# A quarter of an expert table's low parts made by the vector engine between its routing steps, with the scalar engine's first 52 blocks written out

## The edit

VectorE makes the low part of the fourth block of each ring turn for the first 12 turns (blocks 3, 7, ..., 47), at four places of each token tile's routing; GpSimd makes the other three. A new semaphore, `u_lo_shared`, counts the low parts of VectorE, and SyncE, ScalarE and TensorE wait on it for these blocks. ScalarE's loop over the first 52 blocks becomes straight code; TensorE's covers 48 blocks and the other 4 are written out. The diff is cut to its core.

```diff
+SHARED = 12
...
                 sp.wait_ge(S["wq_lo_made"], HC - RING + b + 1)
                 sp.dma_start(ring[:, s * D:(s + 1) * D], experts_u[b]).then_inc(w_loaded[s], 16)
 
-            with sp.Fori(1, NK // RING) as i:
+            with sp.Fori(1, SHARED + 1) as i:
                 for k in range(RING):
                     s = (U_SLOT + k) % RING
-                    sp.wait_ge(S["u_lo_made"], 2 + i * RING + k - RING + 1)
+                    if k < RING - 1:
+                        sp.wait_ge(S["u_lo_made"], 2 + (i - 1) * (RING - 1) + k + 1)
+                    else:
+                        sp.wait_ge(S["u_lo_shared"], i)
+                    sp.dma_start(ring[:, s * D:(s + 1) * D], experts_u[i * RING + k]).then_inc(w_loaded[s], 16)
+            with sp.Fori(SHARED + 1, NK // RING) as i:
+                for k in range(RING):
+                    s = (U_SLOT + k) % RING
+                    sp.wait_ge(S["u_lo_made"], 2 - SHARED + i * RING + k - RING + 1)
                     sp.dma_start(ring[:, s * D:(s + 1) * D], experts_u[i * RING + k]).then_inc(w_loaded[s], 16)
             for b in range(RING):
                 s = (U_SLOT + b) % RING
-                sp.wait_ge(S["u_lo_made"], 2 + NK - RING + b + 1)
+                sp.wait_ge(S["u_lo_made"], 2 - SHARED + NK - RING + b + 1)
                 sp.dma_start(ring[:, s * D:(s + 1) * D], experts_v[b]).then_inc(w_loaded[s], 16)
             with sp.Fori(1, NK // RING) as i:
                 for k in range(RING):
...
                 pool.wait_ge(S["tiles_done"], WQ_AT + HC - 4 + k + 1)
                 wq_low(HC // 4 - 1, k + 2)
             pool.sem_inc(S["u_lo_made"], 2)
-            with pool.Fori(0, NK // RING) as i:
+            def u_low(i, k):
+                raw, _, _ = expert_tile(i, k)
+                pool.wait_ge(S["u_hi_made"], i * RING + k + 1)
+
+                pool.wait_ge(S["u_done"], i * RING + k + 1)
+                pool.tensor_tensor(halves_of(w_lo, k, D), raw, halves_of(w_hi, k, D), ALU.subtract)\
+                    .then_inc(S["u_lo_made"], 1)
+
+            with pool.Fori(0, SHARED) as i:
+                for k in range(RING - 1):
+                    u_low(i, k)
+            with pool.Fori(SHARED, NK // RING) as i:
                 for k in range(RING):
-                    raw, _, _ = expert_tile(i, k)
-                    pool.wait_ge(S["u_hi_made"], i * RING + k + 1)
-
-                    pool.wait_ge(S["u_done"], i * RING + k + 1)
-                    pool.tensor_tensor(halves_of(w_lo, k, D), raw, halves_of(w_hi, k, D), ALU.subtract)\
-                        .then_inc(S["u_lo_made"], 1)
+                    u_low(i, k)
 
             pool.wait_ge(S["u_done"], 2 + NK)
             for k in range(DC):
...
                 act.wait_ge(sem, count)
 
                 act.wait_ge(S["u_hi_used"], i * RING + k + 1)
-                act.wait_ge(S["u_lo_made"], i * RING + k + 1)
+                before = i * RING + k - 2
+                if before >= 0 and before < SHARED * RING and before % RING == RING - 1:
+                    act.wait_ge(S["u_lo_shared"], before // RING + 1)
+                elif before >= 0:
+                    act.wait_ge(S["u_lo_made"], 2 + before - min(before // RING, SHARED) + 1)
                 act.activation(halves_of(w_hi, k, D), raw, ACT.Copy).then_inc(S["u_hi_made"], 1)
 
             def gelu(i, k):
...
             high_part(0, 1)
             act.sem_inc(S["gelu_done"], 4)
             act.sem_inc(S["samp_kept"], 4)
-            with act.Fori(0, BEFORE_ROUTES // RING) as i:
-                for k in range(RING):
-                    high_part(i, k + 2)
-                    gelu(i, k)
+            for b in range(BEFORE_ROUTES):
+                high_part((b + 2) // RING, (b + 2) % RING)
+                gelu(b // RING, b % RING)
 
             high_part(BEFORE_ROUTES // RING, 2)
             act.wait_ge(S["route_ready"], 1)
...
             chain.settle()
 
 
+            def shared_low(n):
+                k = RING - 1
+                raw, _, _ = expert_tile(n, k)
+                dve.wait_ge(S["u_hi_made"], n * RING + k + 1)
+                dve.wait_ge(S["u_done"], n * RING + k + 1)
+                dve.tensor_tensor(halves_of(w_lo, k, D), raw, halves_of(w_hi, k, D), ALU.subtract)\
+                    .then_inc(S["u_lo_shared"], 1)
+
             for n, (_, r) in enumerate(TOKEN_TILES):
+                shared_low(4 * n)
                 chain(dve.tensor_copy(route_idxf[0:r, n], route_idx[0:r, n]))
                 halves = route_val[0:r, n].rearrange("p (h c) k -> p h c k", c=2)
                 first = halves[:, :, 0, :].unsqueeze(3).to_broadcast([r, 8, TOP, TOP])
...
+                    if hp == 2:
+                        shared_low(4 * n + 1)
+                    if hp == 6:
+                        shared_low(4 * n + 2)
 
                 for op, arg, c2, dst in ((ALU.logical_shift_right, 4, 0, first_id), (ALU.bitwise_and, 15, 1, second_id)):
                     chain(dve.tensor_single_scalar(pos_part[0:r, :], top_pos[0:r, :], arg, op))
...
                     chain(dve.tensor_tensor(oh4, oh4, ids.unsqueeze(2).to_broadcast([r, 8, TOP, TOP]), ALU.mult))
                     chain(dve.tensor_reduce(dst[0:r, n, :], oh, AX.X, ALU.add))
+                    if c2 == 0:
+                        shared_low(4 * n + 3)
 
                 chain(dve.tensor_copy(denom[0:r, n, :], best[:, :, 0]))
                 chain(dve.tensor_tensor(best, best, denom[0:r, n, :].unsqueeze(2).to_broadcast([r, 8, TOP]), ALU.subtract))
...
                 sub_scores(3)
 
 
-            def u_block(i, k):
+            def u_block(i, k, shared=False):
                 out, hi, lo = psum[:, 4 + k, :], halves_of(w_hi, k, D), halves_of(w_lo, k, D)
                 pe.wait_ge(S["u_hi_made"], i * RING + k + 1)
                 pe.wait_ge(S["samp_kept"], i * RING + k + 1)
...
                     pe.matmul(out[:, 0:WIDE], part(hi, c, P), h_hi[:, at:at + WIDE], start=(c == 0), stop=False)
                     last = pe.matmul(out[:, 0:TP], part(hi, c, P), h_lo[:, at:at + TP], start=False, stop=False)
                 last.then_inc(S["u_hi_used"], 1)
-                pe.wait_ge(S["u_lo_made"], 2 + i * RING + k + 1)
+                if shared and k == RING - 1:
+                    pe.wait_ge(S["u_lo_shared"], i + 1)
+                elif shared:
+                    pe.wait_ge(S["u_lo_made"], 2 + i * (RING - 1) + k + 1)
+                else:
+                    pe.wait_ge(S["u_lo_made"], 2 - SHARED + i * RING + k + 1)
                 for c in range(DC):
                     last = pe.matmul(out[:, 0:T], part(lo, c, P), token_part(h_hi, c), start=False, stop=(c == DC - 1))
                 last.then_inc(S["u_done"], 1)
 
             pe.wait_ge(S["h_lo_made"], DC // 2 + 1)
-            with pe.Fori(0, BEFORE_ROUTES // RING) as i:
+            with pe.Fori(0, SHARED) as i:
                 for k in range(RING):
                     pe.wait_ge(S["gelu_done"], i * RING + k + 1)
-                    u_block(i, k)
+                    u_block(i, k, shared=True)
+            for b in range(SHARED * RING, BEFORE_ROUTES):
+                pe.wait_ge(S["gelu_done"], b + 1)
+                u_block(b // RING, b % RING)
 
             def slot_columns(n, src):
                 for g, (t0, r) in enumerate(TOKEN_TILES):
```

More of the change, by code:

```diff
@@ L138, in build_program @@
             ln_odd q_evac score_filled score_free wq_hi_made wq_lo_made h_hi_made h_lo_made u_hi_made
-            u_hi_used u_lo_made u_done gelu_done route_ready route_exp gates_normed route_filled
+            u_hi_used u_lo_made u_lo_shared u_done gelu_done route_ready route_exp gates_normed route_filled
             route_copied iota_placed rows_ready g_filled g_copied g_applied gelu_kept gelu_back cells_made samp_kept h_restored
@@ L867, in _ @@
                     act.wait_ge(S["u_hi_used"], 2 + NK - 1 + k)
-                    act.wait_ge(S["u_lo_made"], 2 + NK - 1 + k)
+                    act.wait_ge(S["u_lo_made"], 2 - SHARED + NK - 1 + k)
                 v_high(0, k)
```

## What the kernel has to compute

```python
q = (t @ wq).reshape(T, PEER_HEADS, 2, PEER_QD // 2)
s = jnp.einsum('thcd,hcnd->thcn', q, sub_keys)
sv, si = lax.top_k(s, PEER_TOPK)
cand = sv[..., 0, :, None] + sv[..., 1, None, :]
cand_id = si[..., 0, :, None] * PEER_NKEYS + si[..., 1, None, :]
top_s, top_c = lax.top_k(cand.reshape(T, PEER_HEADS, -1), PEER_TOPK)
experts = jnp.take_along_axis(cand_id.reshape(T, PEER_HEADS, -1), top_c, axis=-1)
g = jax.nn.softmax(top_s, axis=-1)
...
pre = jnp.einsum('cd,chkd->chk', xb, u_tab[eb])
act = jax.nn.gelu(pre, approximate=False) * gw
return jnp.einsum('chk,chkd->cd', act, v_tab[eb])
```

## The kernel as it stood

| what | before |
|---|---|
| time, median of 3 runs | 1203.47 us (1202.66 to 1206.82) |
| profiled execution: its time, its span | 1202.06 us, 1200.4 us |
| TensorE (PE) busy | 1135.0 us (95%) |
| VectorE (DVE) busy | 823.3 us (69%) |
| ScalarE (ACT) busy | 538.0 us (45%) |
| GpSimd (POOL) busy | 457.7 us (38%) |
| low parts of this table on GpSimd, from 374 to 820 us | 128 of them, 335.4 us |
| share of the chain that ended last: PE, issue, POOL, DVE | 80%, 7%, 5%, 5% |

### One profiled run, no edit

The page is one execution under the profiler, slowest core; times in us unless marked ns, Lnnn a source line. Parts: engine busy times, 40 slices in busy tenths (PEclk is TensorE's granted clock), DMA queues, the critical chain, the costliest instruction groups (busy, mean ns, idle before and its releaser), DMA issues.

```text
span 1200.4 us, 22934 instructions
## 1 busy us (share of the span) xinstructions
PE 1135.0 (95%) x7693; PEld 1027.9 (86%) x7693; DVE 823.3 (69%) x1825; ACT 538.0 (45%) x959; POOL 457.7 (38%) x243
## 2 busy tenths in 40 slices
PE   7998897898799999999999999999999999999997
PEld 7997675588699998989999999998888888878886
DVE  4446926556699999965666677745666668657666
ACT  4334335333335766765444444443333334334433
POOL 1010325042467999996666666665000003000000
PEclk9999998999899999999999999999999999999998
DMA  6773577335143454444443333344555558445552
GB/s 242 257 278 151 172 247 272 107 105 175 54 140 126 172 175 151 173 166 142 138 140 140 139 133 133 138 150 162 194 193 193 193 192 325 168 156 188 181 193 88
DMA packets 55824, 205.39 MB, mean 171 GB/s; under 512 B 6336, under 2 KB 6336, under 8 KB 55392
## 3 DMA queue, kind: packets, MB, share of 16 engines
q1 hardware_dynamic: 48960, 177.30, 42.7%
q0 software_dynamic: 6528, 27.20, 6.7%
q10 hardware_dynamic: 288, 0.31, 0.1%
HBM read 201.41 MB, written 3.38 MB: 171 GB/s over the span
## 4 chain that ended last, share of the span: by engine, by line
PE 80%; issue 7%; POOL 5%; DVE 5%; ACT 2%; DMA 1%; POOLq 0%; DVEq 0%; ACTq 0%
PE psum L1875 29%; PE psum L1819 9%; PE psum L1814 9%; PE psum L1815 8%; PE psum L1548 5%; PE psum L1849 5%; PE psum L1549 4%; PE psum L1552 4%; POOL w_lo L588 4%; PE psum L1793 1%; PE psum L1751 1%; PE psum L1747 1%; DMA arena<-k_cache_dram 1%; PE psum L1748 1%; PE psum L1532 1%
## 5 line engine op out<-in xcount | busy, mean ns | idle before, releaser
L588 POOL TENSOR_TENSOR w_lo<-ring,w_hi 128x1024 fp32r<-128x1024 f32 x128 | 335.4, 2628 | 115.6 <-ACT w_hi L812 115.3
L1814 PE MATMUL psum<-h_hi,w_hi 128*128 128x272 f32 x1024 | 261.6, 294 | 0.0
L1815 PE MATMUL psum<-h_lo,w_hi 128*128 128x256 f32 x1024 | 255.0, 281 | 0.0
L863 ACT ACTIVATE w_hi<-ring 128x1024 fp32r<-128x1024 f32 x128 | 135.6, 1061 | 215.9 <-PE psum L1875 208.2
L812 ACT ACTIVATE w_hi<-ring 128x1024 fp32r<-128x1024 f32 x128 | 135.5, 1059 | 165.5 <-PE psum L1815 130.6
L1814 PEld LDWEIGHTS psum<-h_hi,w_hi 128*128 128x128 f32 x1024 | 192.8, 188 | 0.3 <-issue 0.2
L1815 PEld LDWEIGHTS psum<-h_lo,w_hi 128*128 128x128 f32 x1024 | 192.9, 188 | 0.0
L1875 PE MATMUL psum<-w_hi,cells_hi 128*128 128x512 f32 x512 | 159.7, 393 | 2.7 <-ACT w_hi L863 2.7
L1407 DVE TENSOR_TENSOR w_lo<-ring,w_hi 128x1024 fp32r<-128x1024 f32 x128 | 157.1, 1227 | 2.8 <-ACT w_hi L863 2.8
L1875 PE MATMUL psum<-w_hi,cells_lo 128*128 128x512 f32 x512 | 158.5, 391 | 0.0
L1819 PE MATMUL psum<-h_hi,w_lo 128*128 128x264 f32 x1024 | 147.2, 286 | 8.8 <-POOL w_lo L588 8.7
(11 more groups left out here) (300 smaller groups left out, 1796.9 us busy)
## 6 DMA issues: line engine op xcount, KB each, us to landing
ring<-experts_u_dram SPq DMA_DIRECT2D x128, 512.0 KB, 3.2
ring<-experts_v_dram SPq DMA_DIRECT2D x128, 512.0 KB, 3.2
ring<-weights_dram SPq DMA_DIRECT2D x78, 512.0 KB, 3.5
arena<-k_cache_dram POOLq DMA_DIRECT2D x16, 576.0 KB, 6.0
arena<-v_cache_dram POOLq DMA_DIRECT2D x16, 512.0 KB, 7.6
kv_out_dram<-arena POOLq DMA_DIRECT2D x1, 2244.0 KB, 8.6
arena<-alibi_dram POOLq DMA_DIRECT2D x1, 1664.0 KB, 8.6
xt<-x_t_dram SPq DMA_DIRECT2D x2, 528.0 KB, 6.0
```

The source lines that it names most:

```text
L588: pool.tensor_tensor(halves_of(w_lo, k, D), raw, halves_of(w_hi, k, D), ALU.subtract)\
L863: act.activation(halves_of(w_hi, k, D), raw, ACT.Copy).then_inc(S["v_hi_made"], 1)
L1814: pe.matmul(out[:, 0:WIDE], part(hi, c, P), h_hi[:, at:at + WIDE], start=(c == 0), stop=False)
L1815: last = pe.matmul(out[:, 0:TP], part(hi, c, P), h_lo[:, at:at + TP], start=False, stop=False)
```

## Forecast, written ahead of the run

The prediction took TensorE as only partly the bound, slowed by GpSimd's low parts in the look-ups; its possible 9.6 us gain would be taken back by VectorE's longer routing, leaving about +2 us: 1205 us, range 1195 to 1212 us.

## On the chip

The edit saved 0.59% of the run time.

The changed kernel takes 1199.18 us (median of 20 runs, 1194.48 to 1202.27); the kernel before, over 20 runs, 1206.31 us (1201.6 to 1210.61). The ratio is 0.9941, 95% interval 0.9929 to 0.9954: about 7.1 us faster. The profiled execution took 1195.77 us, its span is 1194.1 us.

What follows compares the result with a forecast made beforehand.

Steps and rivals of the forecast that it cites:

- the forecast of no change: Whole kernel: about +2 us remains, 1205 us; chance of a time within 0.3% put at 0.36.
- what bounded the stage, and how much lay there: One-hot look-ups: GpSimd's low parts slow TensorE, 3.2 us per token tile, so at most about 9.6 us to win.
- what 12 low parts cost VectorE: VectorE's routing: 12 low parts of 1.23 us, 14.7 us, plus some 12 us waiting for GpSimd's running low parts.
- The sum: VectorE's routing: 14.7 + 12 - 12 - 12.9, ending about 2 us behind the point where ScalarE takes it up now.
- how much less VectorE's own steps would wait: VectorE's routing: its own steps wait less beside three GpSimd low parts than beside four, estimated at 11 to 13 us.
- its 12.9 us of slack: VectorE's routing: 12.93 us to spare before the exponentials, predicted to be more than used up.
- the table loads lie off the path: ScalarE: table loads that straight code may save lie off the path, like most of its work; no gain counted.
- The strongest way to the other side: VectorE's routing still ends in its old slack, TensorE keeps all it wins: about 1194 us; chance of faster 0.30.

## Looking back

### Why the prediction was wrong

The prediction said 1205 us, within 2 us of before: TensorE could win at most 9.6 us by waiting less for GpSimd's low parts, but VectorE's routing, with 12 low parts more, would end later by as much. Measured were 1199.2 us, 7.1 us or 0.59% faster (ratio 0.9941, 0.9929 to 0.9954). The range of 1195 to 1212 us held the time; the forecast of no change did not hold.

**The cause of the gain** is that TensorE waits less for GpSimd's low parts: its weight loads for the low pass idled 11.6 us for them before and 4.5 us after, 7.1 us less. Two things of about equal size bring this about. With VectorE's low parts alone the stage from the first low part to the gates is 4.1 us shorter and that idle time 7.6 us; with ScalarE's blocks written out alone it is 3.4 us and 8.0 us; with both 7.3 us and 4.5 us. The whole times agree that both are needed: the whole interval of either alone (ratio 0.9985, 0.9966 to 1.0004, and 0.9973, 0.9957 to 0.9988) lies above that of both. The first works as GpSimd has three low parts to make in a turn of four blocks instead of four. The second works through ScalarE's activation tables: the loop of four blocks held two loads of 1.28 us per turn, the straight code holds none, and with the loads put back into the straight code the stage is 3.4 us longer again and the idle time 7.6 us.

**Right: what bounded the stage, and how much lay there.** It was estimated that the look-ups cost TensorE 9.6 us. With the fourth low parts made by nobody it runs through them at full rate, and the stage is 11.4 us shorter; the written-out code, which that run has too, gave 3.4 us by itself.

**Near in size, other in kind: what 12 low parts cost VectorE.** The sum had 14.7 us of work and 12 us of waiting for GpSimd, 26.7 us. In the change they took 1.41 us each, 16.9 us, and VectorE idled 7.3 us ahead of them for a high part or for TensorE, 24.2 us in all. What GpSimd adds is thus only the 2.2 us over 14.7: nine of the twelve took 1.22 to 1.23 us, three 1.89 to 2.01. They hardly meet GpSimd because GpSimd, which now skips one block in four, has no work at that moment: it sat idle 3.48 us around one of them. Put on top of the kernel before, where GpSimd skips nothing, twelve such subtractions lengthened the routing by 34.5 us and the kernel by 23 us, more than the sum had.

**The step that failed: how much less VectorE's own steps would wait.** It was put at 11 to 13 us, an estimate for three low parts beside them instead of four. It was 25.7 us, as the routing became 1.5 us shorter with 24.2 us more in it; four kinds of short steps make 24.3 us of this, from 30.7 to 6.4 us, many of them from 2.3 us each to 0.2. Three parts instead of four are about half of it: with the fourth parts made by nobody the routing was 12.2 us shorter than before, as estimated (that kernel has the written-out code too, which by itself made the routing 8.3 us longer). The other half the estimate did not have: with the parts in it VectorE's other steps were about 13.5 us shorter still. VectorE's part waits for the same high part that marks the skipped block, and so the short steps behind it fall into GpSimd's gap: behind the six parts in the look-ups two steps each took 0.21 to 0.23 us, with no low part of GpSimd beside them. That this place is what saves the 13.5 us is read from the traces; no run put the parts elsewhere. So where the sum had the routing 14.7 us longer, more than its 12.9 us of slack, it took 148.5 us instead of 150.0, ended 7.08 us ahead of the gates' reduction, and held up nobody.

**Also wrong: the table loads lie off the path.** The prediction put them there with most of ScalarE's work, and ScalarE is indeed busy only 45% of the span. But a load stands between the word that a buffer is free and the next high part, and that high part starts GpSimd's low part. In the fourth turn of each token tile most of one load came through, 1.1 us of 1.28, three times. With the written-out code alone the kernel was 3.2 us faster (ratio 0.9973, 0.9957 to 0.9988). That run also shows why the halves belong together: TensorE already stood idle there for 0.7 us until the routing was done, and a stage any shorter needs VectorE's routing relieved as well.

The strongest way to the other side, waits of VectorE for GpSimd that shrink so far that the routing ends in its old slack, is what happened. Its 1194 us counted all of the 9.6 us; in the look-ups TensorE still makes 81 and 76 matmuls in 10 us instead of 84. That it came within 5 us is in part luck: VectorE's low parts alone shortened the stage by 4.1 us, and the written-out code, which it put at nothing, by 3.4 us.

Open stays how the 3.4 us of the written-out code divide in the kernel before, where not only the turns of the look-ups but also the second turn of the stage was longer, 12.6 us for four blocks instead of 11.7. The whole-time cost of the loads put back is 2.3 us by the two ratios (0.9960 and 0.9941), whose intervals overlap, against 3.4 us in the stage. The sizes of the halves rest on the stage, of one execution for each kernel: behind it the profiled executions of these kernels, other than the one with extra subtractions, differ by up to 2.5 us (654.1 to 656.6 us), without a known cause.

### What to carry to other kernels

Where two engines block each other, moving one piece in four can free more time on the receiver than the pieces cost (here 25.7 us against 24.2), when the receiver does it just as the giver skips its turn: look in the trace for short steps that take ten times their own length, and add up what they would give back. Price such a move in the moved state; the same work put on top lengthened the routing by 2.9 us each here, where the moved pieces cost 2.0 us each with their waits. And an engine at 45% can still sit in a hand-over: look for what stands between its wait and its next signal, such as a table load once in each turn of a loop.

### What the runs showed of the hardware

- With the loads put back, a table load took 1.283 us, and the next activation began 1.30 us after the load's start (414.15, 415.45 us), with no further pause. The Trainium skill, page "ScalarE: Activation LUTs", section "What ACT_TABLE_LOAD costs", adds a drain of about 1380 ns to every switch to another set. In this trace none shows: the load began after 1.51 us of idle time, where the same high part in the changed kernel, without a load, began after 1.53 us. The measurement decides.
- VectorE's search steps in the routing (maxima, indices, replacement) took 396 to 430 ns before and after, beside a low part of GpSimd or not; subtractions, products, casts and copies could take longer beside one (a product 4.37 us where it took 2.3 alone, a cast 2.33 where it took 0.23). In the kernel with twelve extra subtractions one and the same subtraction took from 1.22 to 3.34 us.
- In that kernel TensorE stood idle for 29.6 us from about 541 us on, and its granted clock was 0.73 in the window from 540 to 550 us and 0.50 in the next.
